# Moving 14 attention items behind the index heads of the 2048-key tile

**Trace summary.** One profiled execution on the slowest core, in us unless ns is written; L12 is line 12 of the kernel. 1 busy time (PEld: TensorE's weight loads), 2 busy tenths in 40 slices (PEclk: granted clock), 3 DMA queues, 4 the chain that ended last, 5 costly groups with the idle time before them and its releaser, 6 DMA issues.

```text
span 959.4 us, 19655 instructions; the slowest of 8 cores (952.1 to 959.4 us)
## 1 busy us (share of the span) xinstructions
PE 867.3 (90%) x7058; PEld 493.9 (51%) x7058; DVE 527.2 (55%) x1373; ACT 505.0 (53%) x914; POOL 160.1 (17%) x273
## 2 busy tenths in 40 slices
PE   4589899989999999999999999977778786799999
PEld 2356555445567667676754445533334344444444
DVE  3388752258854433445434778998395979111111
ACT  2488842246549997200147664468989885500000
POOL 2046641012112111122000000012111102110000
PEclk9799999999999999999999999999999999899999
DMA  8969519955126879699542222040000005595453
GB/s 196 284 204 203 173 38 166 156 98 92 23 45 115 145 128 164 103 160 166 103 88 45 45 44 45 2 89 1 1 2 1 1 1 89 132 190 162 142 143 115
DMA packets 28735, 98.32 MB, mean 102 GB/s; under 512 B 7257, under 2 KB 9313, under 8 KB 22881
## 3 DMA queue, kind: packets, MB, share of 16 engines
q0 software_dynamic: 9792, 59.05, 37.1%
q1 hardware_dynamic: 18850, 38.02, 13.1%
HBM read 145.22 MB, written 10.81 MB: 163 GB/s over the span
## 4 chain that ended last, share of the span: by engine, by line
PE 71%; ACT 12%; DMA 7%; DVE 5%; issue 3%; POOL 1%; SPq 0%; ACTq 0%; DVEq 0%; POOLq 0%
PE psum L1055 28%; PE psum L1227 12%; PE psum L914 10%; DMA t<-w_kv 3%; ACT t L1824 3%; ACT t L1826 3%; PE psum L964 3%; PE psum L882 3%; DVE t L1501 3%; PE psum L979 2%; DMA t<-xall 2%; PE psum L981 2%; DMA t<-t 2%; PE psum L943 2%; PE psum L1126 1%
## 5 line engine op out<-in xcount | busy, mean ns | idle before, releaser
L1055 PE MATMUL psum<-t,t 128*128 128x384 bf16 (+2 forms) x1920 | 301.1, 311 | 0.1
L1055 PEld LDWEIGHTS psum<-t,t 128*128 128x128 bf16 x1920 | 180.5, 98 | 99.1 <-issue 17.0
L1824 ACT ACTIVATE t<-psum 128x1024 bf16<-128x1024 f32 x140 | 140.8, 1027 | 46.1 <-PE psum L964 33.3
L1501 DVE TENSOR_SCALAR_CACHE_REDUCE t<-t,t 128x512 bf16<-128x512 f32 (+6 forms) x98 | 151.4, 1545 | 2.9
L914 PE MATMUL psum<-t,t 128*128 128x512 bf16 x512 | 117.0, 383 | 0.0
L1227 PE MATMUL psum<-t,t 128*128 128x512 bf16 x512 | 111.5, 379 | 0.0
L1826 ACT ACTIVATE t<-psum 128x1024 bf16<-128x1024 f32 x72 | 73.5, 1022 | 30.9 <-PE psum L981 30.8
L979 PE MATMUL psum<-t,t 128*128 128x512 bf16 x144 | 56.7, 394 | 32.2 <-DVE t L1517 12.5
L1671 DVE TENSOR_TENSOR t<-psum,t 128x512 f32<-128x512 f32 (+1 forms) x36 | 22.8, 634 | 114.2 <-PE psum L1227 107.2
L882 PE MATMUL psum<-t,t 128*128 128x512 bf16 x272 | 75.4, 397 | 7.8 <-DMA t<-w_kv 7.8
L1227 PEld LDWEIGHTS psum<-t,t 128*128 128x128 bf16 x512 | 49.7, 98 | 59.1
(11 more groups left out here) (213 smaller groups left out, 1130.2 us busy)
## 6 DMA issues: line engine op xcount, KB each, us to landing
t<-w_f POOLq DMA_DIRECT2D x20, 1024.0 KB, 11.8
t<-xall SPq DMA_DIRECT2D x17, 1024.0 KB, 17.3
t<-w_q POOLq DMA_DIRECT2D x4, 2048.0 KB, 18.1
t<-w_out POOLq DMA_DIRECT2D x4, 2048.0 KB, 18.0
t<-xall SPq DMA_DIRECT2D x32, 256.0 KB, 4.5
y_own<-t SPq DMA_DIRECT2D x32, 256.0 KB, 3.2
t<-w_kv POOLq DMA_DIRECT2D x4, 592.0 KB, 22.9
v_own<-t SPq DMA_DIRECT2D x8, 128.0 KB, 4.8
```

Of the source, the lines that this page charges most:

```text
L1055: ins = pe.matmul(ps[bk][:, 0:nn], lhsT=Wf[l % NF][:, kt, sub * 128:(sub + 1) * 128], rhs=xnT_own[:, kt, c0:c0 + nn], start=kt == 0, stop= ...
L1501: chain(v.tensor_scalar(out=jb[:, 0:nk], in0=IS[p][:, 0:nk], scalar1=bis[:, 6:7], scalar2=None, op0=ALU.is_ge, op1=ALU.add, accum_out=bis[ ...
L1824: ac.activation(out=Rh[ORD[i] % 5], in_=PP[i % 2], func=AF.Relu)._wait_ge(s_qk, ORD[i] + 1).then_inc(s_rl, 1)
```

**Starting point.**

| | before |
|---|---|
| time, median of 3 runs | 971.71 us (956.46 to 973.02) |
| the profiled execution: its own time | 961.28 us |
| the profiled execution: span of the slowest core | 959.4 us |
| PE, DVE, ACT, POOL busy | 867.3, 527.2, 505.0, 160.1 us |
| from 660 to 820 us: PE, DVE, ACT busy (of 160 us) | 120.61, 120.92, 129.77 us |

**Reference program.**

```python
def index_scores(qi, wi, ki, q_pos, k_pos):
    dots = jnp.einsum("bthd,bld->bthl", qi.astype(jnp.float32), ki.astype(jnp.float32))
    s = jnp.einsum("bth,bthl->btl", wi.astype(jnp.float32), jax.nn.relu(dots))
    return jnp.where(k_pos[None, None, :] <= q_pos[None, :, None], s, -jnp.inf)

def blk(args):
    qb, qib, wib, tb = args
    sc = index_scores(qib, wib, ki, tb, k_pos)      # 16 index heads of 64
    _, idx = lax.top_k(sc, topk)                    # topk = 256
    valid = idx <= tb[None, :, None]
    return sparse_attend(qb, take_rows(k, idx), take_rows(v, idx), valid)   # 8 heads, 2 KV heads
```

**Patch.** The list of items behind the heads of places 1 to 4 is put together in another way. Before, six heads of place 5 came first, and the slots of places 0 to 2 (14 items) lay between its other 26; the slots of places 3 and 4 (18) lay between the heads of place 6, those of place 5 (16) between the heads of place 7, and 24 items came last. After, no slots lie between the heads of place 5; 22 items lie between the heads of place 6, 10 between those of place 7, and 40 come last. The slots keep their own order, the first six heads of place 5 still run in the input projection (n_ahead = 6), and no instruction is added or removed.

```diff
     ITEMS += head_items(1) + head_items(2) + head_items(3) + head_items(4)
     n_tail_items = len(ITEMS)
-    for hp, sps in ((5, (0, 1, 2)), (6, (3, 4)), (7, (5,)), (None, (6, 7))):
+    all_slots = [("slots", p, 2 * n) for p in range(8) for n in range(2 * TORD[p] + 2)]
+    for hp, s0, s1 in ((5, 0, 0), (6, 0, 22), (7, 22, 32), (None, 32, 72)):
         hs = head_items(hp) if hp else []
-        sl = [("slots", p, 2 * n) for p in sps for n in range(2 * TORD[p] + 2)]
+        sl = all_slots[s0:s1]
         done = 0
-        if hp == 5:
-            ITEMS += hs[:6]
-            hs = hs[6:]
         for j, it in enumerate(hs):
             ITEMS.append(it)
             while done < (j + 1) * len(sl) // len(hs):
                 ITEMS.append(sl[done])
                 done += 1
         ITEMS += sl[done:]
     n_ahead = 6
     n_tail_items += n_ahead
```

**Estimate beforehand.** The item list, no longer VectorE's masks, was to bound the stage: the output projection starts near 825 instead of 839.2 us, about 14 us saved. Taking 13 off a profiled 959 to 961 gave 946 us, range 938 to 960.

**After the run.** Run time went down by 0.75%.

| | before | after |
|---|---|---|
| time, median of 7 runs | 959.41 us | 949.36 us |
| lowest | 956.46 us | 948.97 us |
| ratio, 95% interval | | 0.9925 [0.99, 0.9949] |
| the profiled execution: own time, span | 961.28, 959.4 us | 949.28, 947.4 us |
| PE, DVE, ACT, POOL busy | 867.3, 527.2, 505.0, 160.1 us | 864.5, 527.4, 505.1, 160.2 us |

In some executions one die shows a lower clock and the time is longer; the ratios leave those runs out, the medians do not. By the ratio the change is worth 7.2 us of 959. The two spans differ by 12.0 us, but not all of that is the change: the input projection ended at 626.7 us before and at 622.2 us after (mean of the eight cores), in code that the change does not touch.

A forecast was written before the change was run, and what follows sets the result against it.

The forecast's parts named there:

- early scores of the 2048-key tile: Stage before the output projection: 14 slots moved away, this tile's scores ready at 665 us, before VectorE is free at 669.0.
- VectorE's chain ends last before, and the list of items after: Same stage: VectorE's searches and masks bind the old kernel; after the change TensorE and ScalarE's item list binds.
- the search of the 2048-key tile starts some 17 us earlier: VectorE's first of three searches: starts at 669 instead of 686.41 us and runs to 715.
- the gain is the mask wait and not the whole shift: Start of the output projection: about 14 us saved, mostly TensorE's 12.54 us mask wait, not all 19 us.
- the last mask comes 19 us earlier: End of VectorE's third search: 801 instead of 820.49 us, with the mask wanted only at 809.
- 24 heads at 1.15 us: First stretch, heads without slots between them: 1.15 us each with stalls, so scores ready at 665 us.
- 50 items with the heads of the 1792-key tile at 1.27 us: Second stretch: 28 heads and 22 slots at 1.27 us each, ending at 729 us.
- 40 slots at 1.42 us: Last stretch, behind the last heads: 40 slots from 766 to 823 us, the output projection starting near 825.
- The strongest way to slower: Last 40 slots: TensorE's clock falls, 1.86 us each, 74 us in all, time near 965 us; slower given 0.04.

**Why the prediction was right, and which term was off.**

The main cause of the result: 40 slots instead of 24 are held back behind the last heads. TensorE so has work for longer while VectorE searches the last tile, the scores of the last two tiles come sooner, and TensorE's wait of 12.5 us for the last mask is gone. What the wait was worth shows in the old kernel with its last three searches cut from 14 to 7 passes: the time fell to 945.35 us, ratio 0.9846, and the last stretch, from the last tile's scores to the output projection, from 51.5 to 36.2 us. Of these 15.2 us 12.5 are the wait; the rest fits the slower matmuls behind it.

That the held-back slots did it shows when each half of the change is made alone. With 40 slots last and the 14 slots left between the heads of the 2048-key tile, the stage from that tile's first scores to the output projection took 188.2 us (201.1 before, 194.8 with the whole change) and the kernel 943.97 and 946.27 us. VectorE's search of that tile waited for its scores as long as before there, 17.4 us, and still the last mask came 13.3 us sooner. With the heads freed of slots and only 24 slots last the stage took 209.4 us, and the kernel 968.27 us. So the early scores of the 2048-key tile, with which the forecast begins, came as it said but were not needed: in the whole change they cost 6.6 us of the stage.

- **That VectorE's chain ends last before, and the list of items after: right.** With 7-pass searches the changed kernel did not get faster: 950.97 us, its stage 194.6 instead of 194.8 us.
- **That the search of the 2048-key tile starts some 17 us earlier, and that the gain is the mask wait and not the whole shift: right.** It started 18.4 us earlier, counted from the tile's first scores, 0.8 us after VectorE came free. Ahead of the next search, of the 1792-key tile, VectorE then stood idle 22.36 us, where some 14 follow from the forecast; by the run with 7-pass searches this cost nothing.
- **That the last mask comes 19 us earlier: too much; 8.1 measured** (174.3 instead of 182.4 us after the first scores), mostly since the list brought that next search's scores some 8 us later than forecast. It was enough: TensorE wanted the mask 4.0 us after it was ready, where the forecast had 8.
- **24 heads at 1.15 us, 27.6 us in all: too short; 30.0 measured.** Without slots between the heads TensorE's granted clock was 0.50, its 1.2 GHz level, for the whole stretch, and ScalarE waited 0.93 us for the sums after every fourth ReLU. With matmuls added there whose result nobody uses the clock was 1.00, the wait 0.28 us and the stretch 26.0 us. The Trainium skill, "TensorE: Matmul & The Clock Gate", Part 1, says of this that the throttled clock is the default and that activity releases it; the trace agrees, 0.50 without the added matmuls and 1.00 with them.
- **50 items with the heads of the 1792-key tile at 1.27 us, 63.5 us in all: the term most mis-sized; 69.3 measured.** The rate was given without a row. In the kernel before the three stretches came to 1.31, 1.22 and 1.25 us an item; the forecast's 1.29 for the first of them counted one slot too many, whose Exp, at 635.95 us, ran ahead of the copy at 637.35 where that stretch starts. The 22 slots now hold the tiles of 256, 512 and 1024 keys, whose halves end after one, two and four items, and eight slots of the 1536-key tile. GpSimd multiplies the second half of a tile by its inverse softmax sums only after it has multiplied the first by its gate, which waits for a transpose six items later, so TensorE stood 3.67 us at one such place and 4.7 us in all, where the kernel before had 1.7. With the two multiplications put first the stretch took 65.0 us. The other 1.5 us stay open.
- **40 slots at 1.42 us: nearly right.** They took 59.8 us, 1.50 each, where 57 were forecast; the 30 items before them took 35.7 instead of 37.
- **The strongest way to slower, a low clock over the last 40 slots at 1.86 us each: did not come.** The clock did fall, but under the heads alone, to 0.50, and was 0.96 in the stretch behind them. The last slots ran at 1.00, each close behind the other.

So the forecast saved 14 us in the stage, and 6.3 to 7.0 came. With the wait gone the old list took 186.3 us, 14.8 less than before; the new list took 194.8, so 8.5 of it were given back. The added matmuls won back 4.0 us in their stretch and 2.7 in the stage, the multiplications put first 4.3 and 4.1, of which up to 1.7 belong to the old list too. By an estimate from these figures 5 to 7 of the 8.5 us are accounted for, and the rest is open; the two were not run in one kernel. The measured 949.36 us lies in the range given, above the 946 named. As the range, 938 to 960, also held the old 959.41 us, the number alone says little: the gain by the ratio, 7.2 us, is just over half of the 13 forecast.

**What to carry to other kernels.**

When one engine waits for another at the end of a stage, look for work whose inputs are already there and hold back as much of it as covers the wait: here 16 more slots held back removed 12.5 us of waiting and the slow matmuls behind it. Moving only the waited-for engine's first input forward shifted its idle time to its next input: with the heads of the 2048-key tile freed of slots and no more slots held back, the idle time before the first search fell from 17.39 to 2.04 us, that before the second grew from 10.40 to 35.41, and the wait stayed 12.5. A rate per item is safe only for the mixture it was read from: where items end short groups, price what follows each group too, on every engine that the group passes through.

**What the hardware showed that was not expected.**

TensorE at its lower clock was busy for only 20.40 of the 30.0 us of heads alone, yet the low clock lengthened the stretch by 4.0 us, through the sums that ScalarE's buffers wait for: the eight matmuls of the sums took 1.05 us there and 0.61 at the upper level. And added matmuls whose result nobody uses made that stretch shorter, 26.0 us on all eight cores, with the clock at its upper level, 1.00, on each of them.
